# Down projection in seven block products over all of K, behind gate and up, the gated blocks passed through DRAM

## The edit

The down projection no longer runs between the gate and up pieces. Gate and up now alternate, g u g u, through all eleven pairs of D_FF tiles. Their gated 2 by 2 block, with three combinations of its quarters (seven blocks of 128 x 516 in all), is stored to a DRAM tensor once per pair. Then down runs as seven block products, each over all eleven steps of K, with four output banks of 2 x 258 columns; each step reads its block of the gated values and its part of w_down from DRAM (some as two or three blocks that VectorE combines). One product stays in PSUM from its predecessor instead of being started anew, as marked in the table of products. In the gate and up pieces the second Silu is issued one unit later on ScalarE, the first two gating multiplications two units and one unit later on VectorE, and the splitting of the gated values into high and low moves to the down steps. The copy o_win, DRAM to DRAM, is issued in layer 1 after the first pair rather than after its last weight load.

```diff
+        downs = ((0, "11", 0, 0, False), (4, "s2", 0, 1, True), (5, "s3", 1, 1, True), (3, "s1", 1, 1, False),
+                 (2, "s4", 0, 1, True), (1, "12", 0, 0, False), (6, "22", 1, 0, False))
...
+        def step_hi(act, l, s):
+            if s >= DOWNS:
+                return
+            u = LU * l + 14 * FP + s
+            act.wait_ge(f_pe, u - 2)
+            act.wait_ge(step_in[s % 5], step_landed[l][s])
+            act.activation(o_ring[s % 8][:, 0, :], o_raw[:, s % 5, :], ACT.Copy).then_inc(g_hi, 1)
+            if downs[s // FP][1][0] == "s":
+                act.wait_ge(s_made, 4 * FP * l + s + 1 - FP)
+            act.activation(f_ring[l][u % 3][:, 0, :], step_source(l, s), ACT.Copy).then_inc(f_hi, 1)
+
+        def step_lo(dve, l, s):
+            if s >= DOWNS:
+                return
+            u = LU * l + 14 * FP + s
+            dve.wait_ge(g_hi, DOWNS * l + s + 1)
+            to = o_ring[s % 8]
+            dve.tensor_tensor(to[:, 1, :], o_raw[:, s % 5, :], to[:, 0, :].bitcast(F32), ALU.subtract).then_inc(g_lo, 1)
+            dve.wait_ge(f_hi, u + 1)
+            to = f_ring[l][u % 3]
+            dve.tensor_tensor(to[:, 1, :], step_source(l, s), to[:, 0, :].bitcast(F32), ALU.subtract).then_inc(f_lo, 1)
...
+        def step_sum(dve, l, s):
+            w = downs[s // FP][1] if s < DOWNS else ""
+            if w not in ("s1", "s2", "s3", "s4"):
+                return
+            dve.wait_ge(step_in[s % 5], step_landed[l][s])
+            dve.wait_ge(f_lo, LU * l + 14 * FP + s - 1)
+            to, raw = s_ab[:, s % 2, :], e_raw[s % 5]
+            if w == "s1":
+                dve.tensor_tensor(to, raw[:, 1, :], raw[:, 2, :], ALU.add).then_inc(s_made, 1)
+            if w == "s2":
+                dve.tensor_tensor(to, raw[:, 1, :], raw[:, 2, :], ALU.add)
+                dve.drain()
+                dve.tensor_tensor(s2b[:, s % FP, :], to, raw[:, 0, :], ALU.subtract).then_inc(s_made, 1)
+            if w == "s3":
+                dve.tensor_tensor(to, raw[:, 0, :], raw[:, 1, :], ALU.subtract).then_inc(s_made, 1)
+            if w == "s4":
+                dve.tensor_tensor(to, raw_of(l, s), s2b[:, s % FP, :], ALU.subtract).then_inc(s_made, 1)
...
+            with sp.Fori(0, (FP - 2) // 3) as j:
+                for r in range(3):
+                    chain([Piece("g", l, r, j), Piece("u", l, r, j), Piece("g", l, r + 1, j), Piece("u", l, r + 1, j)], 4)
+            g, u = Piece("g", l, FP - 1), Piece("u", l, FP - 1)
+            chain([Piece("g", l, FP - 2), Piece("u", l, FP - 2), g, u], 4)
+            for s in range(DOWNS):
+                load_step(sp, l, s, u)
...
+        def load_step(sp, l, s, v):
+            block, w, _, _, _ = downs[s // FP]
+            k, got = s % FP, step_in[s % 5]
+            if s < 5:
+                sp.wait_ge(f_pe, v.unit((2, 4, 4, 5, 5)[s]))
+            else:
+                sp.wait_ge(f_lo, v.unit(7) + s - 4)
+                sp.wait_ge(g_lo, DOWNS * l + s - 4)
+            if s < FP:
+                sp.wait_ge(h_out, 16 * (FP * l + k + 1))
+            sp.dma_start(o_raw[:, s % 5, :], hid_dram.ap()[k][:, block, :]).then_inc(got, 16)
+            top_, low = A[f"w_d{l}"][k], A[f"w_d{l}"][FP + k]
+            if w == "11":
+                sp.dma_start(raw_of(l, s), top_[:, 0:512]).then_inc(got, 16)
+            if w in ("s2", "s3"):
+                sp.dma_start(e_raw[s % 5][:, 0:2, :].rearrange("p a c -> p (a c)"), top_).then_inc(got, 16)
+            if w == "s1":
+                sp.dma_start(e_raw[s % 5][:, 1, :], top_[:, 512:]).then_inc(got, 16)
+            if w in ("s2", "s1"):
+                sp.dma_start(e_raw[s % 5][:, 2, :], low[:, 512:]).then_inc(got, 16)
...
-                if n == 0 and pb:
-                    tail_act(act, pb)
+                if n == 1 and pb and pb.kind == "g":
+                    silu(act, pb, 1)
...
+        def store_hid(act, b):
+            act.wait_ge(h_made, b.part(1, 1))
+            to = hid_dram.ap()[b.at(1, b.p0 - FP * b.l)]
+            act.dma_start(to, h4[:, 0:7, :]).then_inc(h_out, 16)
...
+            if l == 1:
+                act.dma_start(O["o_win"], A["win"].rearrange("b r c -> b (r c)")).then_inc(sw_o, 16)
+            with act.Fori(0, (FP - 2) // 3) as j:
+                for r in range(1, 4):
+                    g, u = Piece("g", l, r, j), Piece("u", l, r, j)
+                    pair_act(act, g, u, Piece("u", l, r - 1, j))
+                    pair_act(act, u, Piece("g", l, r + 1, j), g)
...
-            dve.tensor_tensor(up_quad(i), up_quad(i), gate_quad(i), ALU.mult).then_inc(f_m, 1)
-
-        def hid_below(dve, b, i):
-            dve.wait_ge(f_h, b.part(4, i + 1))
-            dve.tensor_tensor(hid_quad(b, i, 1), up_quad(i), hid_quad(b, i, 0).bitcast(F32), ALU.subtract).then_inc(hid_ready, 1)
+            if i == 0:
+                if b.first:
+                    dve.wait_ge(o_lp, 4 * (b.l + 1))
+                if not (b.first and b.l == 0):
+                    dve.wait_ge(h_out, b.part(16, 0))
+            dve.tensor_tensor(h4[:, (0, 7, 2, 1)[i], :], up_quad(i), gate_quad(i), ALU.mult).then_inc(f_m, 1)
...
-                    if b.kind == "u":
-                        dve.drain()
-                        gated(dve, b, 0)
+                if n == 4 and b.kind == "u":
+                    dve.drain()
+                    gated(dve, b, 0)
                 if n == 5:
                     added(dve, b, 1, ZB, 5, 3)
-                    if b.kind == "u":
-                        dve.drain()
-                        gated(dve, b, 1)
                 if not (b.first and b.kind == "g" and n == 0):
                     unit_lo(dve, *ahead(b, nb, n + 2))
                     if n < 2:
                         sums(dve, b, 0, n + 1)
+                if n == 6 and b.kind == "u":
+                    dve.drain()
+                    gated(dve, b, 1)
...
+        def behind_dve(dve, b, n):
...
+            dve.drain()
+            if n == 0:
+                gated(dve, b, 2)
+                gated(dve, b, 3)
+            if n == 1:
+                dve.tensor_tensor(h4[:, 3, :], h4[:, 7, :], h4[:, 0, :], ALU.subtract)
+                dve.tensor_tensor(h4[:, 5, :], h4[:, 2, :], h4[:, 7, :], ALU.subtract)
+            if n == 2:
+                dve.tensor_tensor(h4[:, 4, :], h4[:, 2, :], h4[:, 3, :], ALU.subtract)
+            if n == 3:
+                dve.tensor_tensor(h4[:, 6, :], h4[:, 1, :], h4[:, 4, :], ALU.subtract).then_inc(h_made, 1)
+
+        def down_dve(dve, l, pb):
+            for s in range(DOWNS):
+                i, k = divmod(s, FP)
+                if s == 0:
+                    ends_dve(dve, pb)
+                step_sum(dve, l, s + 3)
+                step_lo(dve, l, s + 2)
+                behind_dve(dve, pb, s)
...
+        def down_pe(pe, l, g, v):
+            U0 = LU * l + 14 * FP
+            for s in range(DOWNS):
+                i, k = divmod(s, FP)
+                pe.wait_ge(f_lo, U0 + s + 1)
+                pe.wait_ge(g_lo, DOWNS * l + s + 1)
+                w_, o_ = f_ring[l][(U0 + s) % 3], o_ring[s % 8]
+                for q in range(4):
+                    bank = q_bank(l, q)
+                    if s == 0:
+                        pe.wait_ge(*((e_c, g.quad(4)), (e_c, v.quad(2)), (e_a, v.quad(4)), (e_c, v.quad(4)))[q])
+                    elif k == 0:
+                        pe.wait_ge(d_x, 28 * l + 4 * (i - 1) + q + 1)
+                        if i == 3:
+                            pe.wait_ge(v_c, 4 * l + q + 1)
                     for wi, ai in ((0, 0), (0, 1), (1, 0)):
-                        for c in range(3):
-                            mm = pe.matmul(ps[:, t + c, 0:CH], w_[:, wi, at * P:(at + 1) * P],
-                                           from_[:, ai, k % 2, c * CH:(c + 1) * CH],
-                                           start=(k == 0 and wi == 0 and ai == 0), stop=(k == kk - 1 and wi == 1))
-                mm.then_inc(f_pe if last or i % 2 else d_half, 1)
+                        for c in range(2):
+                            mm = pe.matmul(ps[:, bank + c, 0:HC], w_[:, wi, q * P:(q + 1) * P], o_[:, ai, c * HC:(c + 1) * HC],
+                                           start=(not downs[i][4] and k == 0 and wi == 0 and ai == 0),
+                                           stop=(k == FP - 1 and wi == 1), skip_group_check=True)
+                    if q == 3:
+                        mm.then_inc(f_pe, 1)
+                    elif k == FP - 1:
+                        mm.then_inc(p_q, 1)
 
         def ffn_pe(pe, l):
-            g0, u0, g1, d0 = Piece("g", l, 0), Piece("u", l, 0), Piece("g", l, 1), Piece("d", l, 0)
-            pair_pe(pe, g0, True, False)
-            pair_pe(pe, u0, False, False)
-            pair_pe(pe, g1, False, False)
-            down_pe(pe, d0, g1)
-            with pe.Fori(0, FP - 3) as j:
-                u, g, d, _ = around(l, j)
-                pair_pe(pe, u, False, True)
```

(134 more changed lines are left out.)

284 lines of the change are left out of this document (97 added, 187 removed).

## What the kernel has to compute

```python
def swiglu(h, w_gu, w_down):
    gu = h @ w_gu
    return (jax.nn.silu(gu[..., :D_FF]) * gu[..., D_FF:]) @ w_down

# in run_trunk, for each of the two layers
x = x + swiglu(rmsnorm(x, prm['g_ffn'][l]), prm['w_gu'][l], prm['w_down'][l])
```

## The kernel as it stood

| what | value |
|---|---|
| time, median of 3 runs | 3274.78 us (3272.04 to 3275.5) |
| profiled execution, its own time | 3269.97 us |
| span of that execution | 3268.1 us |
| TensorE matmuls busy | 2968.2 us (91%) |
| VectorE busy | 1719.7 us (53%) |
| ScalarE busy | 1164.7 us (36%) |
| GpSimd busy | 498.6 us (15%) |
| mean granted TensorE clock | 0.947 |
| moved by DMA | 173.36 MB, 53 GB/s over the span |
| f_raw loads (feed-forward weights) | 132 of 512 KB, 3.5 us to landing |

### Its profile

The page is one execution under the profiler, slowest core; times in us unless marked ns, Lnnn a source line. Parts: engine busy times, 40 slices in busy tenths (PEclk is TensorE's granted clock), DMA queues, the critical chain, the costliest instruction groups (busy, mean ns, idle before and its releaser), DMA issues.

```text
span 3268.1 us, 54059 instructions
## 1 busy us (share of the span) xinstructions
PE 2968.2 (91%) x21047; PEld 2771.1 (85%) x21047; DVE 1719.7 (53%) x2809; ACT 1164.7 (36%) x2151; POOL 498.6 (15%) x404
## 2 busy tenths in 40 slices
PE   5999959898999999999889588989689899999998
PEld 5999938798999999998788467777269899999998
DVE  5112762557565656562031667776145766656564
ACT  5212413434233233341323566665042523332331
POOL 0000130013111111200000244443000321121111
PEclk9999979899999999999889689999789999999999
DMA  4110042111111111112410000001311111111113
GB/s 151 59 46 20 1 137 82 75 45 52 44 47 58 45 45 51 46 50 75 142 33 21 1 1 1 2 1 33 124 72 46 47 51 45 51 52 45 51 52 124
DMA packets 63768, 173.36 MB, mean 53 GB/s; under 512 B 7409, under 2 KB 28031, under 8 KB 62479
## 3 DMA queue, kind: packets, MB, share of 16 engines
q1 hardware_dynamic: 48936, 153.18, 14.5%
q10 hardware_dynamic: 14664, 17.90, 1.7%
HBM read 157.25 MB, written 17.99 MB: 54 GB/s over the span
## 4 chain that ended last, share of the span: by engine, by line
PE 59%; DVE 10%; issue 5%; DVEq 4%; ACT 4%; SPq 2%; DMA 1%; POOL 0%; POOLq 0%; ACTq 0%
PE ps L2175 19%; PE ps L2215 15%; PE ps L358 13%; PE ps L2968 2%; PE ps L2925 1%; DVE f_ring L1697 1%; PE ps L2452 1%; ACT f_ring L1688 1%; PE ps L2912 1%; DVE f_hid L1988 1%; DVEq L1897 1%; PE ps L1464 1%; PE ps L2914 1%; DVEq L1903 1%; DVE s_ab L1905 1%
## 5 line engine op out<-in xcount | busy, mean ns | idle before, releaser
L2175 PE MATMUL ps<-t,f_ring 128*128 128x258 f32 x4224 | 542.4, 287 | 32.2 <-DVE u_b L1980 15.9
L2175 PEld LDWEIGHTS ps<-t,f_ring 128*128 128x128 f32 x4224 | 526.5, 193 | 39.9 <-issue 20.3
L2215 PE MATMUL ps<-f_hid,f_ring 128*128 128x344 f32 x2880 | 459.5, 320 | 0.0
L2215 PEld LDWEIGHTS ps<-f_hid,f_ring 128*128 128x128 f32 x2880 | 454.4, 188 | 0.0
L2175 PE MATMUL ps<-b,f_ring 128*128 128x258 f32 x3168 | 397.2, 284 | 0.0
L2175 PEld LDWEIGHTS ps<-b,f_ring 128*128 128x128 f32 x3168 | 389.8, 190 | 0.0
L358 PE MATMUL ps<-h_hi,w_hi 128*128 128x344 f32 x1248 | 274.9, 330 | 31.3 <-DVE h_lo L417 13.0
L2043 DVE TENSOR_TENSOR xT<-xT,ps 128x1032 f32<-128x1032 f32 x160 | 196.3, 1227 | 171.6 <-PE ps L2215 171.6
L1688 ACT ACTIVATE f_ring<-f_raw 128x512 fp32r<-128x512 f32 x220 | 138.4, 630 | 410.7 <-PE ps L2215 217.5
L2100 POOL TENSOR_TENSOR g_b<-g_b,nb_r 128x1032 f32<-128x1032 f32 x44 | 126.2, 2867 | 989.4 <-DVE g_b L1980 989.4
L358 PE MATMUL ps<-h_lo,w_hi 128*128 128x344 f32 x1248 | 268.9, 324 | 0.0
(11 more groups left out here) (535 smaller groups left out, 4431.4 us busy)
## 6 DMA issues: line engine op xcount, KB each, us to landing
f_raw<-w_f SPq DMA_DIRECT2D x132, 512.0 KB, 3.5
w_raw<-w_a SPq DMA_DIRECT2D x27, 512.0 KB, 3.5
xT<-xT SPq DMA_DIRECT2D x2, 4128.0 KB, 15.5
w_raw<-w_o SPq DMA_DIRECT2D x16, 512.0 KB, 3.6
pages<-cmp SPq DMA_DIRECT2D x64, 128.0 KB, 2.5
w_raw<-w_b SPq DMA_DIRECT2D x9, 512.0 KB, 3.6
o_y<-xT SPq DMA_DIRECT2D x8, 516.0 KB, 2.6
w_raw<-w_mem SPq DMA_DIRECT2D x8, 512.0 KB, 5.8
```

Of the source, the lines that this page charges most:

```text
L2175: mm = pe.matmul(ps[:, bank + c, 0:HC], w_[:, wi, k * P:(k + 1) * P], operand[:, ai, k, c * HC:(c + 1) * HC], start=(start and k == 0 and ...
L2215: mm = pe.matmul(ps[:, t + c, 0:CH], w_[:, wi, at * P:(at + 1) * P], from_[:, ai, k % 2, c * CH:(c + 1) * CH], start=(k == 0 and wi == 0 a ...
```

## Expected

The prediction took TensorE to set the pace in both feed-forward stages. From 3275 us it took 52 for down, added 3 for VectorE and 57 for new turns, and took off 12 and 3: 3268 us, range 3226 to 3312.

## Timing with the edit

New time over old: 0.9966, so close to no change.

The changed kernel takes 3263.83 us (median of 12 runs, 3251.85 to 3277.08) against 3274.89 us before (median of 12, 3268.35 to 3279.94). The ratio is 0.9966, with a 95% interval of 0.9954 to 0.9977: faster by 11 us, or 0.34%.

The account below looks back on a forecast made before the run.

Parts of the forecast that it names:

- Down by fewer and shorter matmuls: Down projection: per layer 1,848 matmuls of 258 columns replace 1,584 of 344, taking off 26 us, 52 us in all.
- The allowance: Second block product of down: 3 us allowed for VectorE, which has two sums per step there.
- The DRAM traffic stays hidden: Down steps: traffic through DRAM stays hidden if the reads keep five steps ahead; no time charged for it.
- A turn from gate to up: Up directly after gate: estimated 2.75 us TensorE wait plus 0.4 us for the clock; 18 new turns cost 57 us.
- The short waits from up to gate: From up to gate: the shorter queue gives back about 12 us, 20 waits of 0.6 us.
- The old turns: Up after gate at a layer's first and last pair, as already before: two old turns give back 3 us.
- The other side: Gate-to-up turns: lower clock after every one, another 2.1 us in each of 20, so about 3310 us.
- The other one: Gate-to-up turns: VectorE finishes before GpSimd takes its turn, stall under 1 us, time near 3230 us.

## Review

### Why the prediction was right in direction and time, and which term missed

The main cause of the outcome: the seven block products took 46 us off the down projection, and gate and up in the new order gave 36 us of it back. Most of that, 42 us before small gains elsewhere, lies at the 18 new turns, the places where up directly follows gate. There VectorE stands still beside GpSimd's passes over the gate block, and TensorE waits for VectorE's first addition. With GpSimd's second half (and the Silu that needs it) held back until that addition, the kernel took 3201.09 us instead of 3263.83; with the passes cut to one column it took 3192.01 us. The prediction was 3268 us with both of these effects in it; 3263.83 us is 4 us off. The direction was nearly open in it: faster had a chance of 0.47, slower 0.41.

- **Down by fewer and shorter matmuls: the mechanism held.** The prediction said 1,848 matmuls at 121.0 ns instead of 1,584 at 157.6 ns, 52 us less, with 3 us given back for VectorE in the second product. They ran at 120.9 ns; down took 228.7 and 228.4 us against 251.6 and 251.5 before, 46 us less. The allowance should have been larger: TensorE waits 2.8 to 2.9 us per layer between the first product and the second. The chain there reads store of the last gated block (5.73 us), then loads (the last 6.39 us), then VectorE's two sums and two low parts for each of three steps, 2.8 us a step. The trace names this as the order of releases; no run took it away.
- **The DRAM traffic stays hidden: nearly.** In the first 35 us of down the DMA engines were busy 83% of the time at 294 GB/s, and the wait of 2.8 us above is all that TensorE shows there.
- **A turn from gate to up: the mechanism held, the size missed.** This is the term that was mis-sized. The prediction took 2.75 us of wait and 0.4 us of clock for each of 18 new turns, 57 us. There are two sizes instead. Where VectorE's second weight sum starts first (all nine new turns of layer 0) the wait is 1.13 to 1.16 us and the clock stays up. Where GpSimd's pass is 0.07 us ahead (all nine of layer 1) it is 2.38 to 2.40 us, and in seven of the nine the next 24 matmuls take about 1.5 us longer. That is 10 + 22 + 10 = 42 us. Forced one way the kernel takes 3237.26 us, forced the other way 3290.58.
- **The short waits from up to gate: held.** The prediction gave back 12 us for 20 waits of 0.6 us. They are gone, but 16 of them were 0.47 us, so it is 10 us. The old turns, at a layer's first and last pair, gave back just under 3 us, as predicted, though the prediction called them two and there are four.
- **Not foreseen.** The loop body of three pairs makes TensorE stop at each jump back, four times 1.3 to 1.9 us, 6 us in all; with the loops written out none is left. The end of the span is 3.4 us shorter, in the trace where the DRAM to DRAM copy was no longer issued ahead of the output's stores; no run parted the two.
- **The other side.** The way to a slower kernel was named as the lower clock after every turn, about 3310 us. With GpSimd forced first, nearly every turn is of that kind, and the kernel took 3290.58 us, 0.54% slower than before; the named way exists, only smaller. The other one, VectorE done before GpSimd takes its turn, was put near 3230 us, with a stall under 1 us; with VectorE's first two weight sums forced ahead it is 3237.26 us, with waits of 1.43 to 1.57 us, as the second half of gate still meets VectorE's last sum.

In numbers: -46 for down, +42 for the new turns, -10 and -3 for the old waits and turns, +6 for the loops and -3 at the end are -14 us. The profiled stages give -13, the medians -11.

That the time came out 4 us off is in part luck. The turns were priced 15 us too high, and three smaller misses made up for 11 us of it: 3 us on down, 2 us on the short waits, 6 us for the loops, which had no term. Nor did the prediction have a reason why one layer would take the short wait and the other the long one; with the same order in every turn the kernel takes 3237 or 3291 us.

### What to carry to other kernels

Before work is moved, look at what runs beside it on the other engines: here the moved down product had been the cover under which GpSimd's passes of 2.4 us and more cost next to nothing, and without it they landed on VectorE's most urgent work. With the passes cut to one column the kernel before gained only 24 us, 22 of them at the four places where up already followed gate, and the changed kernel gained 72. A gain in matmuls is only half counted until the place where they covered something is read in the trace. Where GpSimd and VectorE start within a tenth of a microsecond of each other, decide the order with a semaphore, and put GpSimd's pass behind the VectorE instruction that TensorE waits for: one wait and a moved Silu were worth 63 us here, nearly six times what the whole change brought.

### What the runs showed of the hardware

A VectorE tensor_tensor of 128 x 512 that met a GpSimd pass already running ended 0.5 us after the pass, at 2.9 us instead of 0.69. The other way round GpSimd's pass took 2.95 us instead of 2.42. A lead of 0.01 to 0.04 us on one side or of 0.04 to 0.07 us on the other decided, and each layer of the profiled execution kept the same outcome through all of its nine new turns, so one layer of the same code was 20 us slower than the other. VectorE's additions from PSUM, with only one input in SBUF, were not stretched beside such a pass: two of them, from 897.14 us beside the pass that began at 896.28, took 1.29 us. Whether the outcome also changes between executions is not shown. The 12 runs of the changed kernel spread over 25 us, the 4 with VectorE's sums first over 9, but the 5 with GpSimd's pass first, whose order is fixed too, over 17.

After waits of 1.13 to 1.6 us in the turns no matmuls were slowed, and after waits of 2.4 us 24 matmuls took 4.6 us instead of 3.15 in most turns, not in all. Behind one loop stop of 1.84 us, in the kernel with the second half held back, 48 matmuls took 7.52 us instead of 6.01. The granted clock of the 24 matmuls behind a short wait, behind a long one, and of 2 us within the latter (the columns are explained below) was 1.00, 0.63 and 0.50, and 0.50 is the lower level, 1.2 GHz:

```profile
906.83:909.99 3.16, 3.16 (x26) 3.16 (x27) 1.85 (x3) 0.10 (x1) 0.00 (x0) 1.00 0.57 171
2888.41:2893.07 4.66, 4.66 (x26) 4.66 (x27) 1.85 (x3) 0.00 (x0) 0.00 (x0) 0.63 0.33 113
2890.00:2892.00 2.00, 2.00 (x11) 2.00 (x10) 0.52 (x1) 0.00 (x0) 0.00 (x0) 0.50 0.45 184
```

The granted clock over the nine new pairs says the same: 1.00, the upper level of 2.4 GHz throughout, in layer 0, and a mean of 0.97 in layer 1, where short stretches were granted less.

```profile
822.82:1205.98 383.16, 368.40 (x3025) 366.12 (x3025) 269.05 (x343) 132.11 (x216) 98.53 (x36) 1.00 0.27 94
...
2619.62:3022.93 403.31, 378.82 (x3024) 376.46 (x3025) 280.38 (x343) 132.05 (x216) 94.23 (x36) 0.97 0.26 89
```

The last two lines are stretches of nine pairs each in the changed kernel. In all five lines the columns are from:to and length in us, busy us and count of TensorE, its weight loads, VectorE, ScalarE and GpSimd, then granted clock, DMA share and GB/s. TensorE sat idle for 15 us of the first stretch and 24.5 us of the second, and was busy 10 us longer in the second for the same 3,024 matmuls.

The jumps back of TensorE's loop cost 1.3 to 1.9 us with a body of 1,008 matmuls and as many weight loads, and nothing that the trace shows with the body before, 480 of each. The profile's queue for instructions shows what differs: from 2700 to 3030 us, within the loops of layer 1, the changed kernel loaded 23 packets of 16 KB (0.38 MB), and from 2700 to 3150 us the kernel before loaded none.

By the Trainium skill (Runtime: NRT & Kernel Launch, "Instruction fetch mechanics") TensorE's instruction memory takes 2,048 instructions. The old body, 960 matmuls and weight loads, lies below that; the new one has 2,016 and 78 waits in the program, which is above it if each wait counts as an instruction, so the two traces agree. The same section says that a taken branch whose target is outside the current window of two pages, 512 instructions by its page size, stalls for a fetch. The old body is longer than that window too, and its jumps showed neither a stop nor a load, so here the measurement decides for the larger size.
